# Moving ten small weight groups to later pairs of neighbourhood attention, and one bias load ahead of their first weights

## What was changed

The ten modulation groups keep their order and their spacing of two pairs. The first is now taken at pair 5 and the last at pair 23, instead of pairs 1 and 19. On SyncE's queue the bias of the second group of heads is now loaded ahead of all three first blocks of modulation weights, instead of between the second and the third. What is computed is the same.

```diff
-        MOD_SLOTS = 3
+        TILES = WIN_TILES + CTX_TILES
+        PAIRS = GROUPS * TILES
+        MOD_SLOTS, MOD_FROM = 3, PAIRS - 2 * MOD_NA + 1
...
-        TILES = WIN_TILES + CTX_TILES
-        PAIRS = GROUPS * TILES
...
-        mods_at = lambda p: [p // 2] if 0 < p < PAIRS and p % 2 and p // 2 < MOD_NA else []
-        mods_before = lambda p: sum(2 * n + 1 < p for n in range(MOD_NA))
+        mods_at = lambda p: [(p - MOD_FROM) // 2] if MOD_FROM <= p < PAIRS and (p - MOD_FROM) % 2 == 0 and (p - MOD_FROM) // 2 < MOD_NA else []
+        mods_before = lambda p: sum(2 * n + MOD_FROM < p for n in range(MOD_NA))
...
                 load(1)
-                load_first_mod(0)
-                load_first_mod(1)
                 load_bias(1)
-                load_first_mod(2)
+                for n in range(MOD_SLOTS):
+                    load_first_mod(n)
```

## What the kernel has to compute

```python
for i in range(DEPTH):                      # DEPTH = 2, D = 1024
    m_l = jnp.split((s_lat @ w_mod[i] + b_mod[i])[:, None, :], 6, axis=-1)   # w_mod[i]: 1024 x 6144
    m_c = jnp.split(s_ctx @ w_mod[i] + b_mod[i], 6, axis=-1)
    hl = modulate(rmsnorm(xl, g_mix_pre[i]), m_l[0], m_l[1])
    ...                                     # layer 0: neighbourhood attention || gated linear attention

def neighbourhood_attention(q, k, v, k_ctx, v_ctx, rpb):    # 8 heads of 64
    ...
    s_lat = jnp.einsum('brqhd,brkhd->bhrqk', qg, kg) * scale + bias[None]
    s_ctx = jnp.einsum('brqhd,bchd->bhrqc', qg, k_ctx) * scale
    p_lat, p_ctx = joint_softmax([s_lat, s_ctx])
    o = einsum('bhrqk,brkhd->brqhd', p_lat, vg) + einsum('bhrqc,bchd->brqhd', p_ctx, v_ctx)
```

## The kernel as it stood

| | us |
|---|---|
| median of 3 runs | 1666.89 (1661.97 to 1667.63) |
| the profiled execution's own time | 1652.06 |
| its span, slowest core (core 7, also core 2) | 1650.2 |
| cores 0, 5 | 1648.7, 1649.3 |
| cores 1, 3, 4, 6 | 1636.8, 1633.5, 1637.9, 1633.8 |
| PE busy, core 7 | 1387.4 (84%) |
| DVE, ACT, POOL busy | 800.9, 632.6, 342.2 |
| NA on core 7, first value transpose to the last pair | about 383 to 543 |

### Profiler output for the unedited kernel

The page is one execution under the profiler, slowest core; times in us unless marked ns, Lnnn a source line. Parts: engine busy times, 40 slices in busy tenths (PEclk is TensorE's granted clock), DMA queues, the critical chain, the costliest instruction groups (busy, mean ns, idle before and its releaser), DMA issues. The chain is left out here.

```text
span 1650.2 us, 25266 instructions; the slowest of 8 cores (1633.5 to 1650.2 us)
## 1 busy us (share of the span) xinstructions
PE 1387.4 (84%) x9964; PEld 1244.3 (75%) x9964; DVE 800.9 (49%) x1520; ACT 632.6 (38%) x1157; POOL 342.2 (21%) x378
## 2 busy tenths in 40 slices
PE   4779999985798658858879999999998984977968
PEld 1678889863566335548879999999998883767967
DVE  1576426313354286555676445556336642644421
ACT  1455224213455354225545333344344531523310
POOL 0253304102110202221231111011333131501100
PEclk9789999996999669979989999999999997988989
DMA  9557335418960636656234222233545445426974
GB/s 274 183 193 242 115 115 188 145 66 275 310 238 12 224 121 219 204 180 229 93 116 128 87 84 78 83 121 117 170 151 134 159 155 160 151 61 203 313 261 148
DMA packets 117830, 268.45 MB, mean 163 GB/s; under 512 B 11904, under 2 KB 64544, under 8 KB 117584
## 3 DMA queue, kind: packets, MB, share of 16 engines
q1 hardware_dynamic: 89104, 213.81, 40.9%
q10 hardware_dynamic: 21840, 33.03, 6.1%
q0 software_dynamic: 6768, 19.99, 3.3%
HBM read 242.08 MB, written 24.72 MB: 162 GB/s over the span
## 5 line engine op out<-in xcount | busy, mean ns | idle before, releaser
L2853 PE MATMUL body_ps<-body_region,body_w_hi 128*128 128x388 f32 (+1 forms) x2496 | 535.1, 317 | 33.0 <-DVE body_w_lo L2970 18.0
L2853 PEld LDWEIGHTS body_ps<-body_region,body_w_hi 128*128 128x128 f32 x2496 | 414.9, 194 | 36.3 <-DVE body_w_lo L2970 20.4
L2853 PE MATMUL body_ps<-body_region,body_w_lo 128*128 128x388 f32 (+1 forms) x1248 | 357.7, 316 | 0.0
L1536 PE MATMUL proj_ps<-proj_area,proj_w_hi 128*128 128x512 f32 (+2 forms) x1040 | 259.0, 348 | 10.3 <-DVE proj_w_lo L1611 5.6
L2853 PEld LDWEIGHTS body_ps<-body_region,body_w_lo 128*128 128x128 f32 x1248 | 225.8, 193 | 0.0
L1536 PEld LDWEIGHTS proj_ps<-proj_area,proj_w_hi 128*128 128x128 f32 x1040 | 186.6, 196 | 30.5 <-issue 11.2
L2970 DVE TENSOR_TENSOR body_w_lo<-body_w_raw,body_w_hi 128x1024 fp32r<-128x1024 f32 (+1 forms) x132 | 160.2, 1215 | 77.5 <-ACT body_w_hi L2875 77.5
L1536 PE MATMUL proj_ps<-proj_area,proj_w_lo 128*128 128x512 f32 (+2 forms) x520 | 169.6, 346 | 0.0
L2875 ACT ACTIVATE body_w_hi<-body_w_raw 128x1024 fp32r<-128x1024 f32 (+1 forms) x132 | 135.5, 1028 | 69.6 <-PE body_ps L2853 50.1
L3080 DVE SCALAR_TENSOR_TENSOR body_wide<-body_ps,pcol,body_wide 128x255 f32<-128x255 f32 (+1 forms) x176 | 89.3, 547 | 139.8 <-ACT body_wide L2950 138.5
L1611 DVE TENSOR_TENSOR proj_w_lo<-proj_w_raw,proj_w_hi 128x1024 fp32r<-128x1024 f32 x57 | 73.8, 1301 | 98.4 <-ACT proj_w_hi L1552 98.3
(11 more groups left out here) (339 smaller groups left out, 1954.8 us busy)
## 6 DMA issues: line engine op xcount, KB each, us to landing
body_w_raw<-in_w_up SPq DMA_DIRECT2D x60, 512.0 KB, 3.7
ring<-in_w_up SPq DMA_DIRECT2D x44, 512.0 KB, 5.2
gla_w_mod<-in_w_mod ACTq DMA_DIRECT2D x14, 1536.0 KB, 7.4
proj_w_raw<-in_w_a SPq DMA_DIRECT2D x41, 512.0 KB, 3.8
body_w_raw<-in_w_dn SPq DMA_DIRECT2D x32, 512.0 KB, 3.6
ring<-in_w_dn SPq DMA_DIRECT2D x16, 704.0 KB, 6.0
na_w_mod<-in_w_mod ACTq DMA_DIRECT2D x7, 1536.0 KB, 13.2
na_bias<-in_na_bias SPq DMA_DIRECT2D x8, 1280.0 KB, 16.5
```

What stands on the lines that cost most here:

```text
L1536: m = pe.matmul(ps[t % 3][:, at:at + n], wt[t % CUT_W][:, K * P:(K + 1) * P], h, start=(K == 0 and i == 0), stop=(K == KD - 1 and i == 2))
L2853: m = pe.matmul(at(j, s), wt[n % CUTS][:, w], h[s][:, K, :], start=(opens(t, K) and i == 0), stop=(shuts(t, K) and i == 2))
```

## A guess before measuring

DMA transfers were taken to set the pace in the first half of neighbourhood attention. Core 7 saved 6.2 us of wait plus about 2 of restart, 8 us; the slowest core about 5.5 to 6, giving 1661 us, range 1653 to 1668.

## Timing with the edit

The edit saved 0.59% of the run time.

| | before | after |
|---|---|---|
| median, runs taken together (16 each), us | 1654.92 | 1647.59 |
| ratio of the runs, 95% interval | | 0.9941 (0.9919 to 0.9962) |
| span of the profiled execution, slowest core | 1650.2 | 1643.7 |
| spans of the eight cores | 1633.5 to 1650.2 | 1628.8 to 1643.7 |

The kernel became faster by 0.59%; the ratio compares means, which is 9.8 us of 1658, the medians differ by 7.3. The 16 runs of the kernel before gave 1654.92, not the 1666.89 of the first three, which all lay in the upper part: six of the 16 are at 1660 to 1668, and none of the changed kernel's.

What follows compares the result with a forecast made beforehand.

Steps and rivals of the forecast that it cites:

- the wait: Pair 5 of neighbourhood attention: TensorE's 6.16 us stop on core 7 for the third block of modulation weights would vanish.
- the margin: At pair 5, about 10 MB instead of 13 MB must have landed, about 10 us earlier at 320 GB/s.
- the level: Whole kernel: 1661 us after the change, range 1653 to 1668, which was 1666.89 less 6.
- the gain on the slowest core: Cores 0, 2 and 5: waits of 5.6, 4.2, 3.3 us plus 1 to 2 for restarts; gain 5.5 to 6 us.
- the slow restart: Pair 5, core 7: low clock after the stop, product 2.74 us instead of 1.47; about 2 us would be saved.
- moving the products: Two products leave pairs 1 and 3, two come in at pairs 21 and 23, 1.47 us each; about zero.
- The danger that was named: Early pairs at half clock without products in pairs 1 and 3, about 1673 us; chance of slower 0.08.

## Looking back

### Why the prediction was right about the wait and wrong about the time

**The main cause, shown.** In the kernel before, TensorE stood still at pair 5 of neighbourhood attention (one pair is one group of heads with one tile of queries) for the third block of modulation weights, 1.5 to 6.2 us on the eight cores, while the DMA engines were full (320 GB/s on core 7). The change asks for the first block at pair 5, at 415.8 to 425.0 us, where it has landed by 404.8 to 411.1 (read from the kernel with only the loads reordered, which waits for it); no core waits any more. Pair 5 went from 9.6 to 5.5 us on the average core and pairs 1 to 3 from 20.1 to 16.7, the end of the stage grew from 16.4 to 19.0, and the whole attention stage went from 149.9 to 143.7 us, the kernel from 1654.92 to 1647.59. With the products moved and the loads in their old order the stage took 143.8 us, with the loads reordered and the products in their old places 154.3: all of the gain is the moved products', none the reordered loads'. With only a quarter of the first three blocks loaded, in the old places and order, the waits vanished too, so it was their bytes that were waited for.

**Right: the wait, though the margin was mis-sized.** The prediction had the wait vanish, because about 10 MB instead of 13 MB of SyncE's queue had to land first, some 10 us earlier. The first block, in the new order, landed at 411.05 us on core 7, when 11 MB had moved since the first load of the stage (37.75 us at 291 GB/s); the third block of the kernel before landed there at 432.61, 21.6 us later, when 17.6 MB had moved (59.4 us at 296 GB/s). That is 4 MB more than stood in SyncE's queue up to it, and most of it can be the two loads of 1.6 MB each for later weights that ScalarE had issued at 404 and 416 us, behind the products of pairs 1 and 3. The new places put those loads off as well, to between 417 and 427 us. The Trainium skill, page "DMA: Bandwidth & Descriptors", section "Queues, rings and completion order", says that each DMA engine takes turns between the queues that have work for it. The trace fits: with ScalarE's two loads under way, 4 MB more than SyncE's own had moved when the third block landed.

**Wrong: the level.** The forecast of 1661 us, 1653 to 1668, was 1666.89 less 6. The kernel before, run again beside the changed one, took 1654.92 us in the median, and the changed one 1647.59, under the range. The step that failed is the starting point: three runs were taken as the kernel's level, although its profiled execution, at 1652.06 us, stood next to them in the same table, 15 us lower. From 1654.92 the same 6 us would have given 1649. A range about a time has to hold the doubt about the level, not only that about the change.

**Wrong in its parts: the gain on the slowest core.** The prediction gave core 7 about 2 us for the slow restart. That was right there: the product took 2.74 us and the scores behind it 2.29, and on core 2 after the change they take 1.47 and 1.44, which is 2.1 us less. But it also read 5.6, 4.2 and 3.3 us of wait on cores 0, 2 and 5 and added 1 to 2 us of restart to each, for 5.5 to 6 us in all, 0.35%. On cores 2 and 5 there was no slow restart at pair 5: the product took 1.47 us after waits of 3.30 and 2.18, and pair 5 lost 3.4 and 2.2 us there. Pair 5 of core 0 lost 6.1. What made up for it came from pairs 1 to 3, of which the prediction had counted only a wait of about 1 us, in its sums of wait: the stage of cores 0, 2 and 5 lost 7.1, 6.7 and 5.6 us. That the sum came out near the prediction's is in part luck.

**How large the gain of the whole kernel is stays open within a few us.** Measured are 0.59% (0.38 to 0.81), 9.8 us between the means, or 7.3 us between the medians. The stage of the four cores with the longest spans lost 7.2 us in the profiled executions, against 6.1 on the average core, and their spans 7.4. They had waited longer: their pair 5 took 10.5 us, that of the other four 8.7. Which cores these are changes from one execution to the next: in 29 runs of the kernel before, taken beside the experiments, each of the eight was the slowest at least once. The change took much of the spread away with the wait: the stage's range over the cores went from 6.5 us to 3.6. What the mean has beyond the 7.3 us is not shown to be the change's: the kernel before had six of its 16 runs at 1660 to 1668 us in that sitting, but its mean in those 29 runs was 1653.6, only 5.7 above the 1647.9 of the changed kernel, measured in the earlier sitting. With the products moved and the loads in their old order the ratio was 0.9973 (0.9944 to 1.0001) at the same stage. Over all cores the mean span was 1638.9 us in the runs of the change and 1638.5 in those with the products moved alone, against 1644.2 in the later runs of the kernel before: 5.4 to 5.8 us.

**Wrong, but small in sum: moving the products is not free of cost or gain.** The prediction set this term to about zero. At the end, where TensorE has hardly an idle place left, the two late products cost 2.6 us on every core. At the start, pairs 1 to 3 gained 3.4: two products are gone from there, of which the one of pair 1 had taken 2.74 us on five cores, and with them a wait for the first block, of 0.5 to 1.8 us on seven cores. How the 3.4 divides among these was not measured. With the products from pair 3 on, half of the late cost was gone (pairs 21 to 23: 17.7 us) and pairs 1 to 3 took 17.6: the stage, at 143.1 us, is no longer than with the change.

**The danger that was named did not come.** The prediction's way to a slower kernel was that without products in pairs 1 and 3 the early pairs would run at the low clock for longer. They did not: pairs 1 to 4 took 24.2 us together instead of 27.7, and from 405 to 420 us the granted clock was 0.96 to 1.00 on every core after the change, 0.86 to 1.00 before.

### What to carry to other kernels

Filler work that sits in an in-order engine between the steps of the main chain is only free if its own data is there; look for the one place where that engine waits for a load which the next step does not need, and take the filler later by as much as the bytes ahead of it need, no more (here a delay of two pairs was as good as one of four). Reordering the loads without moving the work that wants them only moves the wait, and can make it dearer. When a forecast is a time, compare the few measured runs with the profiled execution first: here that difference was twice the gain.

### What the runs showed of the hardware

A stop of TensorE does not always cost a slow restart. In the kernel before, the product of pair 5 took 1.47 us after stops of 1.5, 2.2, 2.2, 2.9 and 3.3 us, and 2.49 and 2.74 us after stops of 4.4 and 6.2. On core 4 it took 2.74 us after 3.1, but there the 28 output matmuls ahead of the stop had already been slow, 3.26 us instead of 1.75.

The granted clock can also fall where TensorE is never idle for long. Behind the value transposes of pairs 4, 10 and 16 (at pair 4 the longest idle time was 0.74 us, on core 2 of the kernel with a quarter of the first weights) the same instructions ran at the full clock or at the low one: the 28 output matmuls of pair 5 took 3.14 us there and 1.75 us with the products from pair 3 on (granted clock 0.61 and 1.00 from 424 to 427 us; the two levels are 2.4 and 1.2 GHz). In one profiled execution of each kernel, at pairs 5, 11 and 17, it fell in 17 of 24 places with a quarter of the first weights loaded, in 7 in the kernel before, in 6 with the loads reordered alone, in 3 with the products moved alone, in 2 with the change, and in none with the products from pair 3 on. The Trainium skill, page "TensorE: Matmul & The Clock Gate", section "What's actually happening", says that the low level is the default and that activity releases it, by how busy the engine has been recently. The two durations, 1.8 times apart, are near the factor of two between the levels. Why kernels with the same code at this place differ so much was not settled. About 1 us of the stage's 6.1 (pairs 6 to 20) is mostly of this kind, and whether the change brought it or the execution happened to have it stays open.
